# The third feed-forward block's gate and up products as 2x2 blocks with seven products, and three norms by wide sums

**Profiler page.** The page is one execution under the profiler, slowest core; times in us unless marked ns, Lnnn a source line. Parts: engine busy times, 40 slices in busy tenths (PEclk is TensorE's granted clock), DMA queues, the critical chain, the costliest instruction groups (busy, mean ns, idle before and its releaser), DMA issues.

```text
span 2065.2 us, 28974 instructions
## 1 busy us (share of the span) xinstructions
PE 2020.8 (98%) x9580; PEld 1649.0 (80%) x9580; DVE 1070.8 (52%) x1454; ACT 793.0 (38%) x1174; POOL 627.7 (30%) x419
## 2 busy tenths in 40 slices
PE   7999999999999999999999999999999999999997
PEld 5777788888887777788888878888888888888886
DVE  6666544343465666444343455699855552332324
ACT  5445444342253445444332244222226352222224
POOL 1111245341134333246341244444444031001013
PEclk9999999999999999999999999999999999999999
DMA  4122235443233433345433232332322322323233
GB/s 154 63 70 64 99 134 172 162 142 102 91 112 92 88 85 82 101 134 173 155 140 102 92 122 69 95 97 96 95 98 92 95 88 92 102 91 101 92 101 103
DMA packets 64035, 218.78 MB, mean 106 GB/s; under 512 B 7793, under 2 KB 9969, under 8 KB 63857
## 3 DMA queue, kind: packets, MB, share of 16 engines
q1 hardware_dynamic: 60912, 213.96, 31.6%
q0 software_dynamic: 3072, 4.20, 1.5%
HBM read 211.83 MB, written 2.10 MB: 104 GB/s over the span
## 4 chain that ended last, share of the span: by engine, by line
PE 88%; DVE 4%; issue 3%; POOL 2%; ACT 1%; DMA 1%; DVEq 0%; SPq 0%; POOLq 0%; ACTq 0%
PE G L1503 28%; PE G L1505 27%; PE G L1504 27%; PE Z L1619 1%; PE O L1656 1%; PE Z L1638 1%; POOL qkv L1358 1%; DVE Z L1021 1%; DVE sp L898 0%; DMA qkv<-tmp 0%; DMA raw<-stream 0%; ACT wh L365 0%; POOL kl L1348 0%; PE Z L1503 0%; PE Z L1505 0%
## 5 line engine op out<-in xcount | busy, mean ns | idle before, releaser
L365 ACT ACTIVATE wh<-raw 128x1024 fp32r<-128x1024 f32 x342 | 362.6, 1060 | 988.4 <-PE G L1505 982.4
L1503 PE MATMUL G<-xh,wh 128*128 128x512 f32 (+1 forms) x1624 | 637.5, 393 | 13.4 <-DVE xl L800 9.2
L1505 PE MATMUL G<-xh,wl 128*128 128x512 f32 (+1 forms) x1624 | 630.5, 388 | 0.0
L1504 PE MATMUL G<-xl,wh 128*128 128x512 f32 (+1 forms) x1624 | 630.2, 388 | 0.0
L771 DVE TENSOR_TENSOR wl<-raw,wh 128x1024 fp32r<-128x1024 f32 x281 | 391.4, 1393 | 181.4 <-ACT wh L365 178.3
L1503 PEld LDWEIGHTS G<-xh,wh 128*128 128x128 f32 x1624 | 305.8, 188 | 86.2 <-issue 18.5
L1503 PE MATMUL G<-yh,wh 128*128 128x512 f32 x944 | 368.0, 390 | 6.7 <-DVE wl L771 3.7
L1505 PE MATMUL G<-yh,wl 128*128 128x512 f32 x944 | 366.2, 388 | 0.0
L1504 PE MATMUL G<-yl,wh 128*128 128x512 f32 x944 | 366.1, 388 | 0.0
L1505 PEld LDWEIGHTS G<-xh,wl 128*128 128x128 f32 x1624 | 305.6, 188 | 63.3
L1504 PEld LDWEIGHTS G<-xl,wh 128*128 128x128 f32 x1624 | 306.0, 188 | 62.0 <-issue 1.0
(11 more groups left out here) (226 smaller groups left out, 1869.5 us busy)
## 6 DMA issues: line engine op xcount, KB each, us to landing
raw<-stream SPq DMA_DIRECT2D x344, 512.0 KB, 3.5
araw<-ada_w SPq DMA_DIRECT2D x48, 512.0 KB, 4.4
qkv<-tmp POOLq DMA_DIRECT2D x64, 64.0 KB, 4.3
h<-x_t SPq DMA_DIRECT2D x8, 256.0 KB, 6.9
fraw<-stream SPq DMA_DIRECT2D x4, 512.0 KB, 4.8
out_t<-h SPq DMA_DIRECT2D x16, 128.0 KB, 1.8
con<-const_d SPq DMA_DIRECT2D x1, 1344.0 KB, 10.1
cs<-c_row SPq DMA_DIRECT2D x1, 512.0 KB, 4.3
```

Source lines behind the costliest of these rows:

```text
L365: eng.activation(wh[s][:, :, :], raw[s][:, :, :], ACT.Copy).then_inc(w_hi, 1)
L1503: eng.matmul(total, hi[:, k, :], src_h[:, k, cols], start=k == 0, stop=False)
L1504: eng.matmul(total, hi[:, k, :], src_l[:, k, cols], start=False, stop=False)
L1505: mm = eng.matmul(total, lo[:, k, :], src_h[:, k, cols], start=False, stop=k == kt - 1)
```

**Timings so far.**

| what | value |
|---|---|
| median of 3 runs | 2068.44 us (2068.41 to 2068.57) |
| the profiled execution | 2067.03 us, its span 2065.2 us |
| TensorE matmul busy | 2020.8 us, 98% |
| TensorE weight load busy | 1649.0 us, 80% |
| VectorE busy | 1070.8 us, 52% |
| ScalarE busy | 793.0 us, 38% |
| GpSimd busy | 627.7 us, 30% |
| chain that ended last, TensorE's share | 88% |

**Reference program.**

```python
h2 = rms_norm(x, norm_ffn_g[l]) * (1.0 + sc2) + sh2
a, bgate = jnp.split(jnp.einsum('bsd,df->bsf', h2, w_ffn_in[l]), 2, axis=-1)
x = x + g2 * jnp.einsum('bsf,fd->bsd', jax.nn.silu(a) * bgate, w_ffn_out[l])
```

**Change tried.** A unit of the third feed-forward block is a product of a weight matrix of 2 x 2 blocks (the gate and up tiles, cut along the contraction into halves of 512) with an activation of 2 x 2 blocks (the same halves, and the halves of 256 tokens). The first 4 of the 22 units stay as they were; for the other 18 the eight block products become seven, by Winograd's scheme: four sums of weight blocks are made for each unit by GpSimd (`block_sums`), four sums of activation blocks are made once by VectorE, each of the seven weight blocks is split into high (`mh`, ScalarE) and low (`ml`, VectorE), and the products are put together by five additions on VectorE (`join`) and three copies on ScalarE (`keep`). The matmuls of these units have 256 columns in place of 512. A unit's host data are now the raw blocks in the same two tiles; `raw0` is loaded again once the four sums and the first two low parts are made, `raw1` once the four sums and all seven low parts are made. The down products stay.

Apart from this, the two earlier feed-forward norms and the layer norm's variance are summed by one matmul with a matrix of ones, and ScalarE makes the inverse root by Ln and Exp, as other norms of the kernel had it; the four narrow matmuls, the power on GpSimd and the matmul that spread the root go.

```diff
@@ -52,7 +52,12 @@
 ADA_TILES = PARTS[0] + KD + PARTS[1]
 ROWS = 4
 assert ADA_TILES * 2 == 48
-U_END = U_FFN[2] + (2 * FT + len(PARTS) * KD) // 2
+PLAIN = 4
+SEVENS = FT - PLAIN
+FIRST_SEVEN = (0, PARTS[0] - PLAIN, PARTS[0] + PARTS[1] - PLAIN, SEVENS)
+U_END = U_FFN[2] + (2 * FT + len(PARTS) * KD) // 2 - SEVENS
+U_DOWN = [U_FFN[2] + PLAIN + KD // 2 * part for part in range(len(PARTS))]
+B_A11, B_A12, B_S1, B_S2, B_S4, B_S3, B_A22 = range(7)
 
 
...
+        ms = con[:, C_MASK:C_MASK + 2 * D].rearrange("p (i k c) -> p i k c", i=4, k=KD // 2)
+        tf = [cs[:, :].rearrange("p (k t) -> p k t", k=KD // 2), tf1[:, :, :]]
+        T_ORDER = (0, 1, 3, 2)
+        SETS = [[z[:, HALVES[0]] for z in zs] for zs in ((Z[0], Z[1], Z[2]), (Z[3], Z[4], O))]
...
+        def block_src(j):
+
+            if j in (B_A11, B_A12):
+                return raw[0][:, KD // 2 * j:KD // 2 * j + KD // 2, :]
+            if j == B_A22:
+                return raw[1][:, KD // 2:KD, :]
+            return ms[:, j - B_S1, :, :]
...
+            def fetch(g, s):
+                src = stream[2 * g + s] if isinstance(g, int) else \
+                    stream[bass.ds(2 * g + s, 1)].rearrange("a p k c -> (a p) k c")
+                eng.dma_start(raw[s][:, :, :], src).then_inc(landed[s], 16)
+
+            def after_seven(q, g):
+
+                for s, blocks in enumerate((2, 7)):
+                    wait_apart(eng, m_sum, 4 * (q + 1), passed)
+                    wait_apart(eng, m_lo, 7 * q + blocks, passed)
+                    fetch(g, s)
+
+            def after_plain(u, g):
+
+                for s in range(2):
+                    eng.wait_ge(w_lo, 2 * u + s + 1)
+                    fetch(g, s)
+
+            with eng.Fori(at, U_FFN[2] + PLAIN) as v:
                 load(v, 0)
                 load(v, 1)
+            for part in range(len(PARTS)):
+                q, last, u = FIRST_SEVEN[part], FIRST_SEVEN[part + 1], U_DOWN[part]
+                after_plain(u - 1, u + q)
+                with eng.Fori(q + 1, last) as m:
+                    after_seven(m - 1, m + u)
+                after_seven(last - 1, u + last)
+                with eng.Fori(u + 1, u + KD // 2) as v:
+                    after_plain(v - 1, v + last)
             for half, cols in enumerate(HALVES):
...
+            def block_hi(q, j, before):
+
+                if j in (B_S1, B_S2, B_S4, B_S3):
+                    eng.wait_ge(m_sum, 4 * q + j - B_S1 + 1)
+                else:
+                    eng.wait_ge(landed[j == B_A22], 16 * (before + q + 1))
+                wait(eng, m_used, 7 * (q - 1) + j + 1)
+                eng.activation(mh[:, j, :, :], block_src(j), ACT.Copy).then_inc(m_hi, 1)
+
+            def seven(q, n, par, before=None, plain=None):
+
+                a, b, c = SETS[par]
+                lo, hi = HALVES
+
+                def keep(out, bank, blocks, read):
+                    eng.wait_ge(m_used, 7 * q + blocks)
+                    wait(eng, joined, 5 * (q - 1) + read)
+                    eng.activation(out, bank, ACT.Copy).then_inc(m_copy, 1)
+
+                def silu(half):
+                    cols = HALVES[half]
+                    eng.wait_ge(joined, 5 * q + (1, 3)[half])
+                    wait(eng, m_mul, 2 * q)
+                    eng.activation(sgt[:, cols], tmp[0][:, cols], ACT.Silu).then_inc(m_silu, 1)
+
+                def blocks(*js):
+                    if plain is None:
+                        for j in js:
+                            block_hi(q + 1, j, before)
+
+                keep(sq[0][:, lo], a, 1, 1)
+                blocks(B_A11, B_A12)
+                silu(0)
+                if plain is not None:
+                    split_hi(plain, 0)
+                keep(sq[0][:, hi], c, 3, 4)
+                blocks(B_S1, B_S2, B_S4)
+                silu(1)
+                if plain is not None:
+                    split_hi(plain, 1)
+                blocks(B_S3)
+                keep(sq[1][:, lo], b, 7, 5)
+                blocks(B_A22)
+                eng.wait_ge(m_mul, 2 * q + 2)
+                eng.activation(tile(xh, n), csb[:, :], ACT.Copy).then_inc(a_hi, 1)
...
@@ -1013,6 +1150,125 @@
                         last(u)
                     u += KD // 2
 
+            def block_lo(q, j):
+
+                eng.wait_ge(m_hi, 7 * q + j + 1)
+                eng.tensor_tensor(ml[:, j, :, :], block_src(j), f32(mh[:, j, :, :]), ALU.subtract).then_inc(m_lo, 1)
+
+            def seven(q, par, plain=None):
+
+                a, b, c = SETS[par]
+                lo, hi = HALVES
+
+                def join(out, x, y, blocks, copies=0, own=0):
+
+                    eng.wait_ge(m_used, 7 * q + blocks)
+                    if copies:
+                        eng.wait_ge(m_copy, 3 * q + copies)
+                    if own:
+                        eng.wait_ge(joined, 5 * q + own)
+                    eng.tensor_tensor(out, x, y, ALU.add).then_inc(joined, 1)
+
+                def times_gate(half, own):
+
+                    cols = HALVES[half]
+                    eng.wait_ge(joined, 5 * q + own)
+                    eng.wait_ge(m_silu, 2 * q + half + 1)
+                    eng.wait_ge(a_lo, 2 * FT + PLAIN + q)
+                    eng.tensor_tensor(csb[:, cols], tmp[1][:, hi], sgt[:, cols], ALU.mult).then_inc(m_mul, 1)
+
+                def blocks(*js):
+                    if plain is None:
+                        for j in js:
+                            block_lo(q + 1, j)
+
+                join(tmp[0][:, lo], b, sq[0][:, lo], 2, copies=1)
+                blocks(B_A11, B_A12)
+                if plain is not None:
+                    split_lo(plain, 0)
+                join(tmp[1][:, lo], a, sq[0][:, hi], 4, copies=2)
+                blocks(B_S1)
+                join(tmp[0][:, hi], b, tmp[1][:, lo], 5, own=2)
+                blocks(B_S2, B_S4)
+                wait(eng, m_mul, 2 * q)
+                join(tmp[1][:, hi], a, sq[0][:, hi], 6)
+                times_gate(1, 4)
+                blocks(B_S3)
+                if plain is not None:
+                    split_lo(plain, 1)
+                eng.wait_ge(m_mul, 2 * q + 1)
+                join(tmp[1][:, hi], a, sq[1][:, lo], 7, copies=3)
+                times_gate(0, 5)
+                blocks(B_A22)
...
+                for part, nt in enumerate(PARTS):
+                    q, end, u = FIRST_SEVEN[part], FIRST_SEVEN[part + 1], U_DOWN[part]
+                    if part > 0:
+                        with eng.Fori(q // 2, end // 2 - 1) as i:
+                            seven(2 * i, 0)
+                            seven(2 * i + 1, 1)
+                    else:
+                        for m in range(q, end - 2):
+                            seven(m, m % 2)
+                    seven(end - 2, 0)
+                    seven(end - 1, 1, plain=u)
+                    if part == len(PARTS) - 1:
+                        last(u)
+                        break
+                    residual(u, gate=M_G2, pairs=KD // 2 - 1)
...
+            def block_sums(q, before):
+
+                for s in range(2):
+                    eng.wait_ge(landed[s], 16 * (before + q + 1))
+                a11, a12 = raw[0][:, 0:KD // 2, :], raw[0][:, KD // 2:KD, :]
+                a21, a22 = raw[1][:, 0:KD // 2, :], raw[1][:, KD // 2:KD, :]
+                for i, (x, y, op, own) in enumerate(((a21, a22, ALU.add, 0), (ms[:, 0, :, :], a11, ALU.subtract, 1),
+                                                     (a12, ms[:, 1, :, :], ALU.subtract, 2),
+                                                     (a11, a21, ALU.subtract, 0))):
+                    wait(eng, m_lo, 7 * (q - 1) + B_S1 + i + 1)
+                    if own:
+                        eng.wait_ge(m_sum, 4 * q + own)
+                    eng.tensor_tensor(ms[:, i, :, :], x, y, op).then_inc(m_sum, 1)
...
+                def hidden(m, n):
+                    eng.wait_ge(a_hi, m + 1)
+                    eng.tensor_tensor(tile(xl, n), csb[:, :], f32(tile(xh, n)), ALU.subtract).then_inc(a_lo, 1)
...
+                    q, end = FIRST_SEVEN[part], FIRST_SEVEN[part + 1]
+                    before, shift = loads_before(q), PLAIN - sum(PARTS[:part])
+
+                    def unit(m):
+                        block_sums(m + 1, before)
+                        hidden(f + PLAIN + m, m + shift)
+                    if part > 0:
+                        with eng.Fori(q, end - 1) as m:
+                            unit(m)
+                    else:
+                        for m in range(q, end - 1):
+                            unit(m)
+                    hidden(f + PLAIN + end - 1, end - 1 + shift)
+                    if part < len(PARTS) - 1:
+                        block_sums(end, loads_before(end))
...
+            def ffn(which, src_h, src_l, hid_h, hid_l, x_before, count=None, ready=x_lo):
                 u, f = U_FFN[which], FT * which
                 for part, nt in enumerate(PARTS):
 
```

(195 more changed lines are left out.)

102 lines of the change are left out of this document (47 added, 55 removed).

**Effect.** The edit cost 2.0% of the run time.

The kernel after takes 2107.7 us (median of 4 runs, 2106.44 to 2109.6) against 2068.43 us: 1.0198 of the time before, 95% interval 1.0186 to 1.021, so 39 us slower.

The account below looks back on a forecast made before the run. TensorE bounds the third block before; after, a loop round `raw1` was expected to outlast its saving. Loop +14, the 3 units ending a part -3, norms -1 to -2: about +9, or 2077 us, within 2053 to 2097.

Parts of the forecast that it names:

- The direction: Whole kernel: slower by about 9 us; chances slower 0.62, faster 0.25, within 0.2% 0.13.
- the loop round `raw1`: Third block's seven-product units: reload waits for the unit's last low part, behind four sums; some 15 units at +0.9, +14 us.
- TensorE would need 9.5 us a unit in place of 10.8: Third block: 84 matmuls of 256 columns replace 48 of 512; 1.3 us less a unit, 23 us over 18 units.
- The loop turns in 11.7 us: Seven-product units: load, sums, high and low parts, PSUM operations take 11.2 us, hand-overs about 0.5; TensorE waits about 2.
- The last units of a part: Third block: the 3 units ending a part have no next sums to wait for; about -1 us each, -3.
- the norms: Norms by wide sums: they lie nearly all under matmuls, so the change gains only 1 to 2 us.
- TensorE's 256-column matmuls: Third block, rival in the experiments: these matmuls and waits for joins set the unit's length; no chance given.
- VectorE's amount of work: Third block, rival in the experiments: VectorE's 14 operations a unit set the unit's length; no chance given.

**Why the prediction was wrong.**

The forecast was 2077 us, within 2053 to 2097: slower by about 9 us. The kernel is 39 us slower. The direction and the mechanism were right; two sizes in the loop round `raw1` were wrong, and a cost at the start of the block was left out.

**The main cause.** In the new units TensorE waits for the preparation of the weight blocks, mostly by way of VectorE: 39.6 us of its waits in the block end with a join of block products, and VectorE comes to the joins between low parts of the next unit. The second tile's buffer, `raw1`, is loaded again only when the last low part of a unit is made. Then come in a row the load (3.5 us), four sums on GpSimd (6.0), a high part on ScalarE (0.6), and on VectorE a low part, a join, a product and the low part that frees the buffer. This loop turns in 13.4 us, where a plain unit took 10.9. With a second pair of load buffers the kernel fell from 2107.7 to 2080.9 us; with the preparation left out (the first new unit's seven blocks used again by all the others) it fell to 2051.0 us, under the kernel before, at 9.8 us a unit and with TensorE never idle in the stretch looked at. So the loss is the preparation. Two links of the loop were shown by changing them: the load, and the sums beside VectorE's low parts, told below.

**TensorE would need 9.5 us a unit in place of 10.8: nearly right.** It was measured at 9.8 with the preparation left out, 1.1 us less than the 10.88 of before; the forecast had 1.3. The saving is real and can't be had while the loop is longer.

**The loop turns in 11.7 us: the step that failed.** It measured 13.4, 1.7 more, and over 15 units that is about 26 of the 30 us by which the forecast was short. The links were the right ones, and two were priced too low. The four sums were put at 5.2 us by GpSimd's additions of the kernel before, 1.29 each; they took 6.0, since the last two took 1.60 and 1.74. VectorE was taken to be free when the last sum's high part was ready; it began 0.70 us later, because its low part of the sum before had taken 1.47 us in place of 0.68. The rest, 0.2 to 0.3, is small differences in the other links.

Both of these are one thing: VectorE and GpSimd held each other up. The slow operations are those that overlap. With three low parts cut to 32 of 512 columns the sums went back to 1.26 to 1.30, the loop to 12.2 us and the kernel to 2084.0 us. The durations behind the prediction were those of operations that nothing held up: GpSimd's 1.29 us for an addition, and VectorE's 1.23 us for 1024 columns. Yet the third block before had a sign of it. GpSimd was busy for 5.6 of 50 us there, but its one subtraction in each unit started while VectorE's was under way, and took 1.66 us for 512 columns, not 1.29 (the kernel before: the group, then one such pair):

```profile
L1406 POOL TENSOR_TENSOR xl<-csb,xh 128x512 f32 x17 | 28.2, 1658 | 243.8 <-ACT xh L565 243.8
...
1748.27 1.23 DVE L771 TENSOR_TENSOR wl<-raw,wh 128x1024 fp32r<-128x1024 f32 x1 [0.32 <-ACT wh L365]
1748.98 1.66 POOL L1406 TENSOR_TENSOR xl<-csb,xh 128x512 f32 x1 [9.22 <-ACT xh L565]
```

The Trainium skill's page "SBUF — State Buffer", section "Who interferes with whom", says that a VectorE instruction with two inputs in SBUF and a GpSimd instruction that reads SBUF shut each other out, and that the second to issue waits until the first has ended. The traces agree: with the low parts cut, one of 32 columns took 0.69 us and ended 0.05 us after the sum beside it, while a join with one input in PSUM took its usual 0.41 us beside a sum.

**The start of the block was left out of the sum.** Before the first new unit VectorE makes the four activation sums and their low parts, in operations of 1024 columns that take 1.2 us alone and 2.0 to 2.3 beside GpSimd. TensorE waited 4.6 us there, and the granted clock of the 10 us around the end of that wait was 0.71. With the preparation left out of all later units the first part was still 3.0 us longer than before, though its four new units should have saved 4.3: the start costs about 7.3 us by that, an estimate. In the middle of the block the clock cost nothing that shows: three units in a row with a mean granted clock of about 0.87 took 13.5, 13.4 and 13.5 us, and the three that followed, at 1.00, took 13.6, 13.5 and 13.4.

**The last units of a part, and the norms: nearly right.** The 3 units with no next block to prepare were put at -1 us each, and the norms at -1 to -2 together; the norms gave twice that. With the third block put back as it was, they took the kernel from 2066.4 to 2062.9 us, -3.4. With the measured sizes the sum comes near: 15 units at 13.4 less 10.88 are +37.8, 3 units at -1.1, by the 9.8 us measured without preparation, are -3.3, the start is +7.3 and the norms are -3.4, together +38.4 us of the measured 39.3. Part by part of the block it fits less well: it gives +13.8, +16.5 and +11.5 us, where +11.6, +18.4 and +13.2 were measured. So the close total owes something to errors that cancel.

**Rivals that fell.** TensorE's 256-column matmuls, of which each has its own weight load, were not the limit: a unit's 84 went through in 9.8 us with the preparation left out, the joins still in place. VectorE's amount of work did not set the 13.4 us either: the second pair of load buffers changed none of it, and a unit became 1.4 us shorter. What stays open is how far the kernel would fall with both loops opened, the load's and the one that showed behind it (GpSimd makes the next sums only after the split of the hidden tile), and how far with another order of joins and low parts on VectorE; neither was tried.

**What to carry to other kernels.**

When a change gives the busiest engine less work by giving the others more, draw the loop from "buffer free" round to "buffer free" again, and compare its turn with the busy engine's time per unit before counting the saving; a single buffer whose release stands at the end of a chain over a load and three engines is where such a saving goes. Durations for VectorE and GpSimd should be taken from rows in which the two work at the same time, if they will do so after the change; the same form at 1.66 and at 1.29 us in one trace is the sign to look for. When one loop is opened, look for the next one behind it: here taking out a 3.5 us load shortened the unit by 1.4.

**What the hardware showed that was not expected.**

A VectorE subtraction of two SBUF operands that starts during a GpSimd addition does not slow down in proportion; it is held until the addition ends. Cut to 32 columns it took 0.53 to 0.71 us and ended 0.04 to 0.05 us after the addition; 512 columns took 1.20 to 1.47 in place of 0.68. It goes the other way as well: a GpSimd addition that started during such a subtraction took 1.60 to 1.75 us in place of 1.29. The wait stands in the profile as busy time of the held instruction, not as idle time ahead of it, so VectorE's busy share of 62% in the third block (30.9 of 50 us) is in part waiting.
